# Sub-keys and two query slabs into other rooms, and one expert row gathered ahead of its list

**Profiler page.** One profiled execution on the slowest core, in us unless ns is written; L12 is line 12 of the kernel. 1 busy time (PEld: TensorE's weight loads), 2 busy tenths in 40 slices (PEclk: granted clock), 3 DMA queues, 4 the chain that ended last, 5 costly groups with the idle time before them and its releaser, 6 DMA issues.

```text
span 557.6 us, 7992 instructions; the slowest of 8 cores (549.8 to 557.6 us)
## 1 busy us (share of the span) xinstructions
PE 473.3 (85%) x3307; PEld 380.8 (68%) x3307; DVE 382.2 (69%) x596; ACT 213.3 (38%) x287; POOL 53.4 (10%) x56
## 2 busy tenths in 40 slices
PE   6999999999999999999999999999999822333334
PEld 4588788888888999989999999778986510000000
DVE  1774587685876888896787688866962298454444
ACT  1763656636646344443344433655431101000000
POOL 0010400202000000000000000111000053423200
PEclk9899999999999999999999999999999975555555
DMA  7994462245069999999989895996479459999995
GB/s 194 329 338 179 150 227 76 112 190 226 1 191 336 326 327 338 348 341 349 327 304 317 285 336 217 328 339 225 189 223 330 202 169 321 342 344 348 340 336 220
DMA packets 22709, 148.13 MB, mean 266 GB/s; under 512 B 3208, under 2 KB 4488, under 8 KB 5520
## 3 DMA queue, kind: packets, MB, share of 16 engines
q1 hardware_dynamic: 17632, 113.00, 59.2%
q0 software_dynamic: 4752, 33.56, 17.5%
q10 hardware_dynamic: 288, 1.05, 0.8%
HBM read 147.34 MB, written 0.13 MB: 264 GB/s over the span
## 4 chain that ended last, share of the span: by engine, by line
PE 66%; DMA 20%; DVE 7%; POOL 2%; issue 2%; ACT 2%; SPq 0%; DVEq 0%; POOLq 0%
PE psum L544 63%; DMA late_slabs<-in_experts,arena 15%; DMA late_slabs<-in_w_q_peer 3%; PE psum L547 3%; DVE slab_lo L1576 2%; DMA slab_raw<-in_w_in 2%; ACT arena L1401 1%; POOL statistics L517 1%; POOL slab_raw L525 1%; POOL late_slabs L525 1%; DVE arena L1875 0%; DVE statistics L1657 0%; DVE arena L1663 0%; ACT slab_hi L1256 0%; DVE arena L2279 0%
## 5 line engine op out<-in xcount | busy, mean ns | idle before, releaser
L1576 DVE TENSOR_TENSOR slab_lo<-slab_raw,slab_hi 128x2048 fp32r<-128x2048 f32 x59 | 134.1, 2288 | 27.9 <-ACT slab_hi L1256 27.8
L1256 ACT ACTIVATE slab_hi<-slab_raw 128x2048 fp32r<-128x2048 f32 x60 | 114.0, 1909 | 57.6 <-PE psum L544 42.6
L544 PE MATMUL psum<-slab_hi,x_parts 128*128 128x512 f32 x400 | 129.6, 396 | 1.2 <-DVE slab_lo L1576 1.2
L544 PE MATMUL psum<-x_parts,slab_hi 128*128 128x256 f32 x704 | 127.6, 283 | 0.0
L544 PEld LDWEIGHTS psum<-x_parts,slab_hi 128*128 128x128 f32 x704 | 110.4, 192 | 0.8
L544 PE MATMUL psum<-x_parts,slab_lo 128*128 128x256 f32 x352 | 99.6, 283 | 0.0
L544 PEld LDWEIGHTS psum<-slab_hi,x_parts 128*128 128x128 f32 x400 | 75.1, 188 | 18.5 <-issue 3.2
L544 PE MATMUL psum<-slab_lo,x_parts 128*128 128x512 f32 x200 | 78.0, 390 | 0.0
L544 PEld LDWEIGHTS psum<-x_parts,slab_lo 128*128 128x128 f32 x352 | 67.5, 192 | 0.0
L517 POOL TENSOR_TENSOR statistics<-statistics,minus_half 128x2 f32<-128x2 f32 (+4 forms) x15 | 21.0, 1403 | 411.6 <-DVE statistics L1599 182.2
L544 PE MATMUL psum<-slab_raw,arena 128*32 128x256 f32 (+1 forms) x176 | 26.0, 550 | 40.5 <-DVE arena L2268 37.6
(11 more groups left out here) (286 smaller groups left out, 526.1 us busy)
## 6 DMA issues: line engine op xcount, KB each, us to landing
arena<-in_w_ada SPq DMA_DIRECT2D x24, 1024.0 KB, 8.9
slab_raw<-in_w_gu SPq DMA_DIRECT2D x22, 1024.0 KB, 10.0
slab_raw<-in_w_in SPq DMA_DIRECT2D x15, 1024.0 KB, 12.3
slab_raw<-in_w_down SPq DMA_DIRECT2D x11, 1024.0 KB, 10.8
slab_raw<-in_w_out SPq DMA_DIRECT2D x8, 1024.0 KB, 6.0
late_slabs<-in_w_q_peer SPq DMA_DIRECT2D x8, 1024.0 KB, 16.0
arena<-in_w_own SPq DMA_DIRECT2D x4, 1536.0 KB, 12.3
slab_raw<-in_w_mem_kv SPq DMA_DIRECT2D x4, 1024.0 KB, 9.2
```

Of the source, the lines that this page charges most:

```text
L544: return PE.matmul(out, lhsT, rhs, start=start, stop=stop)
L1256: ACTE.activation(slab_hi[:, slot, :], raw[:, slot, :], ACT.Copy).then_inc(hi_made[slot], 1)
L1576: DVE.tensor_tensor(slab_lo[:, slot, :], raw[:, slot, :], slab_hi[:, slot, :].bitcast(f32), ALU.subtract).then_inc(lo_made[slot], 1)
```

**Starting point.**

| what | value |
|---|---|
| time, median of 3 runs | 560.52 us (558.8 to 561.12) |
| profiled execution, its own time | 558.94 us |
| its span, slowest core (core 2) | 557.6 us |
| spans of the 8 cores | 549.8 to 557.6 us |
| TensorE, VectorE, ScalarE, GpSimd busy | 85%, 69%, 38%, 10% |
| DMA moved, over the span | 148.13 MB, mean 266 GB/s |
| chain that ended last | TensorE 66%, DMA 20%, VectorE 7% |
| of it, gathers of experts | 15% |
| of it, query slabs | 3% |

**Computes.**

```python
x = x + gate1 * jnp.einsum('bsm,md->bsd', mixed, w_out[l])
h2 = rms_norm(x, g_norm2[l]) * (1 + scale2) + shift2
x = x + gate2 * peer(h2, w_q_peer[l], sub_keys[l], expert_u[l], expert_v[l])

def peer(h, w_q, sub_keys, expert_u, expert_v):
    q = jnp.einsum('bsd,dq->bsq', h, w_q).reshape(b, s_len, PEER_HEADS, 2, PEER_HALF)
    scores = jnp.einsum('bshpc,hpnc->bshpn', q, sub_keys)
    top_s, top_i = lax.top_k(scores, PEER_TOPK)            # 16 of 128, for both halves
    cand_s = top_s[..., 0, :, None] + top_s[..., 1, None, :]
    cand_i = top_i[..., 0, :, None] * PEER_NKEYS + top_i[..., 1, None, :]
    best_s, best_pos = lax.top_k(cand_s, PEER_TOPK)        # 16 of 256
    best_i = jnp.take_along_axis(cand_i, best_pos, axis=-1)
    gate = jax.nn.softmax(best_s, axis=-1)
    ...
        u = jnp.take(expert_u, ib, axis=0)
        act = jax.nn.gelu(jnp.einsum('td,tkd->tk', xb, u), approximate=False)
        vv = jnp.take(expert_v, ib, axis=0)
        return jnp.einsum('tk,tkd->td', gb * act, vv)
```

**Modification.** The queue issues the two last input slabs before it waits for the output gains. The sub-keys go out right behind the gains, to where they stood before. The query slab of k = 7 goes, in two halves, to a piece of the arena and to the second half of the residual, once the core's own residual rows are copied out of it. Two output slabs follow; then, after the wait for the sums of the first attention, the query slab of k = 6 goes to a piece of the arena; then the other late slabs, of which the high and low buffers of slot 0 now take none. The products of queries begin with k = 7 and 6. Three small tiles move to other places. For the first head the indices of the maxima are searched before the sums are made, and the row of the largest pair is gathered by itself; the other seven of its list wait as before.

```diff
+QUERY_ORDER = (7, 6, 0, 1, 2, 3, 4, 5)
...
-        mix_own, mixed_turned = carve(5120, 2, P), carve(6144, KT, OWN)
+        mix_own, mixed_turned = carve(4736, 2, P), carve(4224, KT, OWN)
...
-        xs_own = carve(6400, QUARTER)
+        xs_own = zs[:, 0:QUARTER]
...
+        late_query = carve(5120, SLAB)
+        first_query = carve(OWN_COLS * KT + TB * D + 256, SLAB // 2), h[:, 1, :]
+
+        def query_weights(k, at, n):
+
+            if k == KT - 1:
+                return first_query[at // (SLAB // 2)][:, at % (SLAB // 2):at % (SLAB // 2) + n]
+            return (late_query if k == KT - 2 else tail_slab(TAIL_OUT + k))[:, at:at + n]
...
+            for n in range(S_VSB, S_END):
+                load(n)
             SP.wait_ge(*after("own_columns_made", 1))
             SP.dma_start(gains.rearrange("p s n -> p (s n)"), a["g_out"]).then_inc(sem("output_gains_loaded"), 16)
-            for n in range(S_VSB, S_END):
-                load(n)
-            for n in range(TAIL_OUT + TAIL_QUERY):
+            SP.dma_start(sk.rearrange("p m n -> p (m n)"), a["sub_keys"]).then_inc(sem("sub_keys_loaded"), 16)
+            queries = a["w_q_peer"].rearrange("n p m -> (n p) m")
+            SP.wait_ge(*after("own_residual_loaded", 16 * QUARTERS))
+            for half in range(2):
+                SP.dma_start(first_query[half], queries[(KT - 1) * P:KT * P, half * D:half * D + D]).then_inc(
+                    sem(f"tail_loaded{TAIL_OUT + KT - 1}"), 16)
+            for n in range(2):
                 load_tail(n)
-                if n == TAIL_OUT - 1:
-                    SP.dma_start(sk.rearrange("p m n -> p (m n)"), a["sub_keys"]).then_inc(sem("sub_keys_loaded"), 16)
+            SP.wait_ge(*after("sb_sums_made", 1))
+            SP.dma_start(late_query, queries[(KT - 2) * P:(KT - 1) * P, :]).then_inc(sem(f"tail_loaded{TAIL_OUT + KT - 2}"), 16)
+            for n in range(2, TAIL_OUT + KT - 2):
+                load_tail(n)
...
-            for k in range(SEL - 1):
-                if k % 8 == 0:
+            POOL.wait_ge(*after("best_chosen", 1))
+            gather(0, tail_slab(0), a["experts"], best_row).then_inc(sem("experts_gathered0"), 16)
+            for k in range(1, SEL - 1):
+                if k in (1, 8, 16, 24):
                     POOL.wait_ge(*after(f"experts_chosen_{k // 8}", 1))
...
-            query_rows(0, range(KT)).then_inc(sem("queries_made_0"), 1)
-            query_rows(1, range(0, 2))
+            query_rows(0, QUERY_ORDER).then_inc(sem("queries_made_0"), 1)
+            query_rows(1, QUERY_ORDER[0:2])
...
+                def find():
+                    for m, row in halves:
+                        V(DVE.max_index(U(ti[:, m, eight_of]), tv[:, m, eight_of], row))
+
+                if not hh and not eight:
+                    find()
+                    V.after()
+                    V(DVE.tensor_copy(tf[:, both_halves, 0:1], U(ti[:, both_halves, 0:1])))
+                    V.after()
+                    DVE.scalar_tensor_tensor(U(best_row), tf[:, 0, 0:1], float(NKEYS), tf[:, 1, 0:1], ALU.mult, ALU.add).then_inc(
+                        sem("best_chosen"), 1)
...
-                for m, row in halves:
-                    V(DVE.max_index(U(ti[:, m, eight_of]), tv[:, m, eight_of], row))
+                if hh or eight:
+                    find()
```

More of the change, by code:

```diff
@@ L196 @@
         "ml_mixed", "sb_mixed", "own_residual_made", "own_normed", "own_x_made",
-        "experts_chosen_0", "experts_chosen_1", "gate_differences_made_0", "experts_chosen_2", "experts_chosen_3",
+        "best_chosen", "experts_chosen_0", "experts_chosen_1", "gate_differences_made_0", "experts_chosen_2", "experts_chosen_3",
         "gate_differences_made_1", "last_rows_made")),
@@ L384, in program @@
         hit, key = carve(2304, 2, TOPK, TOPK), carve(2816, 2, TOPK, TOPK)
-        last_rows = carve(2080, 2)
+        last_rows, best_row = carve(2080, 2), carve(2082, 1)
         spread = [carve(3328 + OWN * n, OWN) for n in range(4)]
@@ L1197, in query_rows @@
                 for k in ks:
-                    PE.wait_ge(*after(f"tail_loaded{TAIL_OUT + k}", 16))
+                    PE.wait_ge(*after(f"tail_loaded{TAIL_OUT + k}", 32 if k == KT - 1 else 16))
                     for j in range(QUARTERS):
                         at = j * 512 + hh * 256
-                        ins = mm(ps[of_quarter(j), (1, 7)[hh], 0:256], x_gained[:, k, :], tail_slab(TAIL_OUT + k)[:, at:at + 256],
-                                 k == 0, k == KT - 1)
+                        ins = mm(ps[of_quarter(j), (1, 7)[hh], 0:256], x_gained[:, k, :], query_weights(k, at, 256),
+                                 k == QUERY_ORDER[0], k == QUERY_ORDER[-1])
                 return ins
@@ L1219, in score_keys @@
                 ins.then_inc(sem(f"keys_scored_{hh}"), 1)
-            query_rows(0, range(KT)).then_inc(sem("queries_made_0"), 1)
-            query_rows(1, range(0, 2))
+            query_rows(0, QUERY_ORDER).then_inc(sem("queries_made_0"), 1)
+            query_rows(1, QUERY_ORDER[0:2])
             turn_queries(0)
-            query_rows(1, range(2, 4))
+            query_rows(1, QUERY_ORDER[2:4])
             score_keys(0)
-            query_rows(1, range(4, KT)).then_inc(sem("queries_made_1"), 1)
+            query_rows(1, QUERY_ORDER[4:]).then_inc(sem("queries_made_1"), 1)
             turn_queries(1)
```

**Predicted.** The prediction took the end as the gathers' start plus 32 MB at about 347 GB/s. Query-slab wait 3.7 + early gather 2.6 = 6.3 us; 560.5 - 6.3 = 554.2 us, range 552.0 to 557.2.

**Outcome.** The edit saved 0.96% of the run time.

| what | before | after |
|---|---|---|
| time, median of 7 runs each | 560.52 us | 555.29 us |
| ratio, 95% interval | | 0.9904 (0.9878 to 0.9929) |
| profiled execution, its own time | 558.94 us | 555.90 us |
| its span, slowest core (core 2) | 557.6 us | 554.6 us |

What follows compares the result with a forecast made beforehand.

Steps and rivals of the forecast that it cites:

- What sets the end: Gathers of experts from 449.46 to 548 us: DMA engines 99% busy at about 347 GB/s; end is the gathers' start plus 32 MB.
- The wait for query slabs: Between ready rows and the copy of the first head's queries: copy starts at 437.9 us instead of 441.62, 3.7 us saved.
- Why the slabs were late: Last query slab is issued only when the final projection product frees its buffer, landing 15.9 us later, at 440.86 us.
- nine loads at 330 GB/s: Query slabs left from 405 us on take 28.6 us; the last lands near 434 us, before the rows at 436.22.
- The early gather: First head's selection: one row set gathered some 2.8 us sooner, the other gathers slip 0.3 us; net 2.6 us saved.
- The gathers' rate stays: During the expert gathers the rate stays the same, so all 6.3 us saved are on the path.
- The slower ending: Near 425 us: 2 MB in front or the late wait delays projection weights, TensorE stands still; 564 us, slower 0.03.

**Why the prediction was right, and where its steps were not.**

The forecast was 554.2 us, 6.3 us saved; measured were 555.29 us and 5.2 us saved. The main cause of the gain: the first gather of experts is issued sooner, on the slowest core at 444.32 us instead of 449.46 (0.9 us of this it already had when its rows were ready, at 435.35 us instead of 436.22). Two things bring the rest about. Taking the sub-keys' 1 MB out of a crowded stretch of loads ends a wait for query slabs (with that alone 558.01 us against 560.57), and gathering the best expert ahead of its list shortens the way to the first gather (with that alone 558.39 us against 561.14). Both together, without the two query slabs' move, took 555.92 us against 560.68, a ratio of 0.9908 where the full change has 0.9904.

- **What sets the end: right.** The prediction took the end for the gathers' start plus their bytes. With all gathers held back 8.8 us the kernel took 8.6 to 9.0 us more (564.32 us, in another round than the change's 555.29).
- **The wait for query slabs: right in kind, its size on the traced core wrong.** 3.7 us were forecast; with all loads moved and the old gather 3.4 us were measured (557.71 us against 561.14). On core 2, the core that the prediction read, the step was mis-sized: it gave the first head's 32 products 1.6 us. The trace before has 128 records for the 64 products of the eight query slabs, two for each, and a run of 80 without a break takes 4.52 us, so 64 take 3.6 us. The wait taken off core 2 is 1.6 us (VectorE's idle time ahead of the first maxima of the scores falls from 8.12 to 6.50, which is what it is where no slab is waited for). The other cores waited 0 to 5.1 us; the time is that of the slowest core, and one core's row is no measure of what the wait costs. That 3.7 and 3.4 us lie so close is luck: the 3.7 came from a product time that was too short, on a core where the wait was 1.6 us.
- **Why the slabs were late: wrong in the main.** The prediction held that the last slab lands late because its buffer comes free late, and that rooms of their own for two query slabs cure it. With the sub-keys alone moved, the last slab is still issued at 425 us on the slowest core and nobody waits more than 0.03 us (6.50 to 6.53 us idle ahead of the maxima on all cores). With the two query slabs alone moved, the last load of the slowest core is issued at 416.54 us instead of 424.95 and lands no sooner (440.62 us against 440.86); the kernel takes 558.97 us against 560.57, and waits of up to 1.7 us remain. What counts most is how many bytes stand in the queue from 404 us on: ten loads of 1 MB before and with the query slabs alone, nine with the sub-keys moved. Why the query slabs alone still gained 1.6 us isn't settled by that count. The prediction's own nine loads at 330 GB/s had the bytes right: after the change the loads are through by 435 us (DMA share 0.03 from 435 to 441). But it read a DMA share of 0.37 for the loads near 381 us from a row of 400 to 405 us; from 381 to 390 the share before was 0.90. The Trainium skill, "DMA: Bandwidth & Descriptors", section "Queues, rings and completion order", says that each DMA engine takes a ring's descriptors in order. The trace fits that: the slab issued at 416.54 us landed 24.08 us later.
- **The early gather: right.** 2.6 us were forecast (its own terms, 2.8 less 0.3, give 2.5), and measured alone were 2.75 by the medians and 3.0 by the ratio. The first gather goes out 2.46 us after the maxima instead of 5.12, as forecast to 0.2 us. The rest of the list is chosen 0.5 us later after the maxima (4.70 us instead of 4.22), not 0.3; but GpSimd, already at work, issues it 0.27 us after it is chosen, where the first gather before took 0.90.
- **The gathers' rate stays: not quite on the traced core.** The prediction took the rate as unchanged. On core 2 it took 108.1 us from the first gather to the end before, and 110.3 after; over the eight cores the mean rose from 107.4 to 108.7. It goes with the moved loads and not with the early gather: with the early gather alone the mean was 107.2 us, with all loads moved and the old gather 108.5. That is a likely place of the missing 1 us, but the ratios of the two parts alone multiply to 0.9885, inside the interval of the change's 0.9904 (0.9878 to 0.9929), so a loss is not shown. Of the 3.0 us between the two spans, core 2 had 1.1 us already at 326 us, ahead of all that the change touches.
- **The slower ending: did not come, but has a trace.** It was that the loads in front might starve TensorE near 425 us. The stretch there is 34.11 us as before. Further in front the chain now has an input slab that lands 17.7 us after its issue, and TensorE waits for VectorE's line 1670 of the kernel after for 0.2 us on core 2, 0.6 on core 5 and 0.9 on core 7; before none of them had that wait.

**What to carry to other kernels.**

When a load lands late, count the bytes that are queued ahead of it before its issue is moved: here 1 MB taken out of the crowded stretch ended the wait, and two rooms of their own for later loads only shortened it. A load that is moved ahead behind a wait can hold back others that went early, as here the third output slab, which was issued near 398 us before and behind the wait for the attention sums, after 404 us, in the kernel after (core 2). Before a wait is priced, read it on all cores, since the slowest core ends the time and the waits here ran from 0 to 5.1 us; and where a phase is bound by bytes, send its first piece as soon as its address is known.

**What the runs showed of the hardware.**

The rate of a core's gathers goes with what the other cores do; these runs don't show it as a cause. Windows before (us, busy us of PE, PEld, DVE, ACT and POOL, granted clock, DMA share, GB/s), first of core 4, which sent its first gather at 443.33 us, then of core 2, which sent it at 449.46:

```profile
452.00:460.00 8.00, 0.00 (x0) 0.00 (x0) 7.55 (x50) 1.45 (x2) 4.74 (x5) 0.50 1.02 369
460.00:530.00 70.00, 27.02 (x200) 5.04 (x200) 36.31 (x77) 5.32 (x27) 19.66 (x21) 0.50 0.99 338
```

```profile
452.00:460.00 8.00, 0.00 (x0) 0.00 (x0) 7.62 (x57) 0.21 (x1) 5.99 (x7) 0.64 0.95 288
460.00:535.00 75.00, 25.95 (x192) 4.83 (x192) 40.72 (x112) 6.57 (x27) 22.99 (x25) 0.50 0.99 340
```

From 452 to 460 us the early core moved 369 GB/s and the late one 288, with the DMA engines busy on both; afterwards both move 338 to 340. The other early cores, 0, 3 and 7, had 359 to 391 there, the late ones, 1, 5 and 6, 283 to 305. Each core's times count from its own start; counted from its own first gather the gap is there too: from 8 to 12 us behind it the early cores moved 385 to 426 GB/s, the late ones 279 to 324. After the change, with the cores closer together (first gathers from 441.05 to 445.02 us instead of 443.33 to 449.98), all eight have 279 to 294 in these eight microseconds, as core 2's window above shows with 294. The two earliest, cores 0 and 6, still had 404 and 412 GB/s from 5 to 8 us behind their first gathers, but core 0 was at 305 in the four microseconds after, and no core was above 381. This goes with the gathers' longer mean, 108.7 us against 107.4. Why all are near 290 there and near 340 later stays open. The Trainium skill, "HBM Reference", section "Specifications (TRN2)", says that two cores share one memory domain, about 425 GB/s for a core alone and about 358 for each of two. The steady 338 and 340 GB/s above lie a little under the shared figure. Before, each pair of neighbours (0 and 1, 2 and 3, 4 and 5, 6 and 7) has one early and one late core, which fits sharing by such pairs; which cores share, no run here shows.
